# A transformer layer with a mixture of experts: weight slots reported free by halves, a ninth slot, the first turn by a diagonal matmul, and a bias moved from TensorE to VectorE

**Trace summary.** The page is one execution under the profiler, slowest core; times in us unless marked ns, Lnnn a source line. Parts: engine busy times, 40 slices in busy tenths (PEclk is TensorE's granted clock), DMA queues, the critical chain, the costliest instruction groups (busy, mean ns, idle before and its releaser), DMA issues.

```text
span 518.5 us, 7968 instructions
## 1 busy us (share of the span) xinstructions
PE 484.8 (94%) x3276; PEld 308.0 (59%) x3276; DVE 241.8 (47%) x393; ACT 176.3 (34%) x258; POOL 15.1 (3%) x29
## 2 busy tenths in 40 slices
PE   4999999999899999999897999999999897988993
PEld 2997998788687888888785434434343332423341
DVE  6767677576472447475368631423142220503143
ACT  2744555767570364245072201110120001200113
POOL 6500000000000000000000000000000000000000
PEclk9999999999996999999998999999999999999997
DMA  8994444440340290756978199999999999999922
GB/s 285 338 366 164 164 163 162 163 163 14 149 162 1 87 393 9 276 211 258 391 274 374 58 423 422 420 420 423 420 421 418 423 423 420 422 422 423 420 104 82
DMA packets 34236, 144.25 MB, mean 278 GB/s; under 512 B 2145, under 2 KB 4209, under 8 KB 21922
## 3 DMA queue, kind: packets, MB, share of 16 engines
q1 hardware_dynamic: 33666, 142.62, 69.8%
q0 software_dynamic: 544, 1.26, 0.8%
HBM read 142.83 MB, written 1.05 MB: 278 GB/s over the span
## 4 chain that ended last, share of the span: by engine, by line
PE 70%; DMA 15%; DVE 7%; ACT 5%; issue 2%; SPq 1%; DVEq 0%
PE bank L1387 28%; PE bank L1628 22%; DMA ring<-in_moe_w 14%; PE bank L1374 9%; PE bank L1639 2%; PE bank L1619 2%; DVE ring_lo L806 1%; DVE work L1299 1%; PE bank L1511 1%; ACT diff L624 1%; PE bank L1510 1%; ACT diff L622 1%; PE bank L1345 1%; SPq L415 1%; DMA work<-in_norm_mix_gain 1%
## 5 line engine op out<-in xcount | busy, mean ns | idle before, releaser
L1628 PE MATMUL bank<-ring,work 128*32 128x512 f32 x1536 | 170.4, 594 | 8.8 <-DMA ring<-in_moe_w 8.0
L1628 PEld LDWEIGHTS bank<-ring,work 128*32 128x32 f32 x1536 | 47.0, 110 | 117.1 <-issue 100.9
L806 DVE TENSOR_TENSOR ring_lo<-ring,w_hi 128x2048 fp32r<-128x2048 f32 x38 | 86.5, 2294 | 25.7 <-ACT w_hi L563 25.7
L563 ACT ACTIVATE w_hi<-ring 128x2048 fp32r<-128x2048 f32 x37 | 70.2, 1910 | 66.7 <-PE bank L1387 37.3
L1387 PE MATMUL bank<-w_hi,x_hi 128*128 128x512 f32 x144 | 40.4, 403 | 1.4 <-DVE work L853 1.4
L1299 DVE SCALAR_TENSOR_TENSOR work<-bank,st,work 128x512 f32<-128x512 f32 x8 | 9.0, 1127 | 67.1 <-PE bank L1628 67.1
L1387 PE MATMUL bank<-w_hi,x_lo 128*128 128x512 f32 x144 | 39.4, 396 | 0.0
L1387 PE MATMUL bank<-ring_lo,x_hi 128*128 128x512 f32 x144 | 39.2, 395 | 0.0
L1387 PEld LDWEIGHTS bank<-w_hi,x_hi 128*128 128x128 f32 x144 | 27.0, 192 | 8.2 <-issue 2.6
L1387 PEld LDWEIGHTS bank<-w_hi,x_lo 128*128 128x128 f32 x144 | 27.6, 192 | 6.0
L1387 PEld LDWEIGHTS bank<-ring_lo,x_hi 128*128 128x128 f32 x144 | 27.6, 192 | 5.9
(11 more groups left out here) (281 smaller groups left out, 583.6 us busy)
## 6 DMA issues: line engine op xcount, KB each, us to landing
ring<-in_moe_w SPq DMA_DIRECT2D x96, 1024.0 KB, 14.7
ring<-in_w_in SPq DMA_DIRECT2D x13, 2048.0 KB, 8.1
ring<-in_w_out SPq DMA_DIRECT2D x2, 2048.0 KB, 10.8
ring<-in_w_in SPq DMA_DIRECT2D x2, 1024.0 KB, 8.9
ring<-in_w_up_b SPq DMA_DIRECT2D x1, 2048.0 KB, 7.4
ring<-in_w_up_c SPq DMA_DIRECT2D x1, 2048.0 KB, 7.4
ring<-in_w_up_a SPq DMA_DIRECT2D x1, 2048.0 KB, 8.1
h_sb<-in_x SPq DMA_DIRECT2D x2, 512.0 KB, 3.8
```

Of the source, the lines that this page charges most:

```text
L563: act.activation(hi(q), raw(q), ACT.Copy).then_inc(w_hi_ready, 1)
L806: dve.tensor_tensor(lo(q), raw(q), hi(q).bitcast(F32), ALU.subtract).then_inc(w_lo_ready, 1)
L1628: ins = pe.matmul(bank[cols, dst, :], lhsT[:, k, first + j * STRIP:first + (j + 1) * STRIP], rhs[e][:, k, :], start=(k == 0), stop=(k == n ...
```

**Starting point.**

| what | value |
|---|---|
| time, median of 3 runs | 519.25 us (518.87 to 520.26) |
| the profiled execution: its own time / its span | 520.25 us / 518.5 us |
| PE busy | 484.8 us (94%) |
| DVE busy / ACT busy | 241.8 us (47%) / 176.3 us (34%) |
| DMA | 144.25 MB, mean 278 GB/s |
| the chain that ended last, by engine | PE 70%, DMA 15%, DVE 7%, ACT 5%, issue 2% |

**Task.**

```python
def rms_norm(x, g):
    return x * lax.rsqrt(jnp.mean(x * x, axis=-1, keepdims=True) + EPS) * g

# mixer
xn = rms_norm(x, norm_mix_gain)                 # 256 x 1024
proj = xn @ w_in                                # 1024 x 7168
# branch A: gMLP over chunks of 128 positions, 4 groups of 128 channels
u = gelu(u); v = rms_norm(gelu(v), g_v)
mixed = einsum('gts,bcsgd->bctgd', tril(w_s), v) + b_s.T[None, None, :, :, None]
y_a = u * mixed
merged = sum(sigmoid(gate_i) * (y_i @ w_up_i))  # i in A, B, C
h = x + merged @ w_out
# mixture of 16 experts, d_ff 512, two experts per token
t = rms_norm(h, norm_ffn_gain)
y = sum_e gate[:, e] * ((silu(t @ w1[e]) * (t @ w3[e])) @ w2[e])
out = rms_norm(h + y, final_gain)
```

**Change tried.**

1. Experts: the weight slots are reported free by halves (`w1_half`, `w3_half`, `w2_half`, then `w1_done`, `w3_done`, `y_done`), and each half is reloaded on its own. W3 of the left expert of a pass gets two slots in turn (slot 0 and the new slot 8), so that it is loaded two passes ahead. Slot 8 lies over tensors of the mixer that are dead by then, and is first filled during the mixer. The load of the final gain moves from the start to after the last W1.
2. Start: the transposition of x is a matmul of x with a diagonal of 1/rms, so it does the row scaling as well; the gain, one value per partition after the turn, is applied by the copies out of the banks. These are now eight of 256 columns each in place of four of 512, and the first projection waits for them one by one. Five matmuls on constants run ahead.
3. Branch A: the bias is loaded to all partitions, and VectorE adds it; the 8 one-row matmuls are gone.
4. `merged_turn(1)` goes ahead of `outs(1)`, and one `splits` goes behind its copy.

```diff
-    W1_SLOTS, W3_SLOTS, W2_SLOTS = ((7, 6), (2, 4)), (0, 3), (5, 1)
+    W1_SLOTS, W2_SLOTS, W3_LEFT, W3_RIGHT, LATE_SLOT = ((7, 6), (2, 4)), (5, 1), (0, 8), 3, 8
-    TIMELINE += [("outs", 0), ("outs", 1), ("merged_turn", 1), ("outs", 2), ("outs", 3)]
+    TIMELINE += [("outs", 0), ("merged_turn", 1), ("outs", 1), ("outs", 2), ("outs", 3)]
...
+            def load_half(b, slot, matrix, e, landed):
+                part = slice(b * 2048, (b + 1) * 2048)
+                sp.dma_start(slot_at(slot)[:, part], matrix[0, e].rearrange("(p k) n -> p (k n)", p=P)[:, part])\
+                  .then_inc(landed[b], 16)
+            def load_pair(b, slots, matrix, idx, landed):
+                for slot, e in zip(slots, idx):
+                    load_half(b, slot, matrix, e, landed)
             for i in range(NC):
+                if i == NC - 6:
+                    sp.wait_ge(a_ready, TT)
+                    for b in range(2):
+                        load_half(b, W3_LEFT[1], moe_w3, 2, w3_left_in[1])
...
-                sp.wait_ge(w1_done, 2 * m + 1)
-                load(W1_SLOTS[0], moe_w1, next_x, w1_in[0])
-                sp.wait_ge(w3_done, 2 * m + 1)
-                load(W3_SLOTS, moe_w3, this_y, w3_in)
-                sp.wait_ge(y_done, 4 * m + 2)
-                load(W2_SLOTS, moe_w2, this_y, w2_in)
-                (the same three again for the second pass of the round)
+                for y, two_on, next_one in ((0, next_x, this_y), (1, next_y, next_x)):
+                    n = 2 * m + y + 1
+                    sp.wait_ge(w1_half, n)
+                    load_pair(0, W1_SLOTS[y], moe_w1, two_on, w1_in[y])
+                    sp.wait_ge(w1_done, n)
+                    load_pair(1, W1_SLOTS[y], moe_w1, two_on, w1_in[y])
+                    sp.wait_ge(w3_half, n)
+                    load_half(0, W3_RIGHT, moe_w3, next_one[1], w3_right_in)
+                    sp.wait_ge(w3_done, n)
+                    load_half(1, W3_RIGHT, moe_w3, next_one[1], w3_right_in)
+                    sp.wait_ge(w2_half, n)
+                    load_pair(0, W2_SLOTS, moe_w2, next_one, w2_in)
+                    sp.wait_ge(y_done, 4 * m + 2 * y + 2)
+                    load_pair(1, W2_SLOTS, moe_w2, next_one, w2_in)
+                    for b in range(2):
+                        load_half(b, W3_LEFT[y], moe_w3, two_on[0], w3_left_in[y])
...
+            sp.wait_ge(w1_done, 2 * last + 1)
+            sp.dma_start(gain, final_gain.partition_broadcast(P)).then_inc(ld_final, 16)
...
             for g in range(4):
-                act.wait_ge(turned, g + 1)
-                act.activation(x_hi[:, 2 * g:2 * g + 2, :], bank[:, SC + g, :].rearrange("p (k t) -> p k t", t=T),
-                               ACT.Copy).then_inc(turn_taken_a, 1)
+            for k in range(KD):
+                act.wait_ge(turned, k // 2 * 2 + 2)
+                act.activation(x_hi[:, k, :], bank[:, SC + k // 2, k % 2 * T:(k % 2 + 1) * T], ACT.Copy,
+                               scale=col(MIX_GAIN + k)).then_inc(turn_taken_a, 1)
...
+            dve.tensor_scalar(rs_diags[:, 0, :], ident[:, :], col(RS), None, ALU.mult).then_inc(head_diag, 1)
...
-            dve.wait_ge(gain_spread, 2)
-            for a in range(TT):
-                dve.scalar_tensor_tensor(out=xn[:, a, :].rearrange("p (b n) -> p b n", b=2),
-                                         in0=h_sb[:, a, :].rearrange("p (b n) -> p b n", b=2), scalar=col(RS + a),
-                                         in1=bank[:, PJ:PJ + 2, :], op0=ALU.mult, op1=ALU.mult).then_inc(xn_ready, 1)
...
+                    mixed = (diffT if a else diff)[:, :, :].rearrange("p m n -> p (m n)")[:, 0:AW]
+                    dve.tensor_tensor(mixed, bank[:, TR + a, :], mix_bias[:, :], ALU.add).then_inc(a_biased, 1)
+                    dve.wait_ge(a_biased, a + 1)
                     dve.tensor_tensor(uT[:, :, a * P:(a + 1) * P], uT[:, :, a * P:(a + 1) * P],
-                                      bank[:, TR + a, :].rearrange("p (g t) -> p g t", t=P), ALU.mult)\
+                                      mixed.rearrange("p (g t) -> p g t", t=P), ALU.mult)\
...
-            for b in range(2):
-                pe.matmul(bank[:, PJ + b, :], ones[0:1, :], gain_row[:, b * CW:(b + 1) * CW], start=True, stop=True)\
-                  .then_inc(gain_spread, 1)
+            for i in range(5):
+                pe.matmul(bank[:, UP + 1, 0:T], ident[:, :], ones[:, :].unsqueeze(1).to_broadcast([P, 2, P]),
+                          start=True, stop=True)
+            pe.wait_ge(ld_gain, 16)
+            pe.transpose(bank[:, UP, 0:KD], gain_rows, ident[0:KD, 0:KD]).then_inc(gain_turned, 1)
             for a in range(TT):
-                pe.wait_ge(xn_ready, a + 1)
+                pe.wait_ge(head_diag, a + 1)
                 for k in range(KD):
-                    ins = pe.transpose(bank[:, SC + k // 2, (k % 2) * T + a * P:(k % 2) * T + (a + 1) * P],
-                                       xn[:, a, k * P:(k + 1) * P], ident[:, :])
+                    ins = pe.matmul(bank[:, SC + k // 2, (k % 2) * T + a * P:(k % 2) * T + (a + 1) * P],
+                                    h_sb[:, a, k * P:(k + 1) * P], rs_diags[:, a, :], start=True, stop=True)
...
-                        pe.matmul(dst, va[:, a, g * P:(g + 1) * P], wsT[:, g, :], start=True, stop=False)
-                        ins = pe.matmul(dst, ones[0:1, :], b_row[0:1, g * P:(g + 1) * P], start=False, stop=True)
+                        ins = pe.matmul(dst, va[:, a, g * P:(g + 1) * P], wsT[:, g, :], start=True, stop=True)
```

More of the change, by code:

```diff
@@ L182, in trunk @@
         wsT = at("wsT", [P, NG, P], V + 4 * AW, F32)
+        LATE = V + 8 * AW
+        late_slot = at("late_slot", [P, 4096], LATE, F32)
+        diff = at("diff", [P, 2, W3], LATE, F32)
+        diffT = at("diffT", [P, 2, W3], LATE + 8 * W3, F32)
+        c_mask = at("c_mask", [P, W3], LATE + 16 * W3, F32)
+        from_here = at("from_here", [P, P], LATE + 20 * W3, F32)
+        lam_in = at("lam_in", [P, 4, BQ], LATE + 20 * W3 + 4 * P, F32)
+        mix_bias = at("mix_bias", [P, AW], LATE + 20 * W3 + 4 * P + 16 * BQ, F32)
+        iota_i = at("iota_i", [P, T + J], LATE + 20 * W3 + 4 * P + 16 * BQ + 4 * AW, I32)
         h_hi = at("h_hi", [P, TT, D], WORK + 4 * 4096)
@@ L212, in trunk @@
         col_rows = late[:, 2 * T:6 * T].rearrange("p (i t) -> p i t", i=2)
+        router_tab = late[:, 6 * T:8 * T]
         scratch = work[:, 4096:5120]
         gated_up = scratch.rearrange("p (a n) -> p a n", a=TT)
-        gain_row = work[0:1, 0:D]
-        gain = sb("gain", [P, D])
+        gain_rows = work[0:KD, 0:P]
+        rs_diags = xn[:, :, 0:P]
         sub_gain = sb("sub_gain", [P, 1])
-        lam_in = sb("lam_in", [P, 4, BQ])
-        b_row = sb("b_row", [1, NG * P])
         rw = sb("rw", [P, KD, E])
@@ L242, in trunk @@
         gated = junk[:, 0:2 * T].rearrange("p (a j) -> p a j", a=TT)
-        rt = diff[:, :, :].rearrange("p m n -> p (m n)")[:, 0:20 * TT * E].rearrange("p (r n) -> p r n", n=TT * E)
+        rt = sb("rt", [P, 20, TT * E])
+        gain = ring[:, W1_SLOTS[0][0], 0:D]
         tab = sb("tab", [P, 96])
@@ L257, in trunk @@
         w1_in = [[sem(f"w1_in{n}{b}") for b in range(2)] for n in range(2)]
-        w3_in, w2_in = [sem(f"w3_in{b}") for b in range(2)], [sem(f"w2_in{b}") for b in range(2)]
+        w3_left_in = [[sem(f"w3_left_in{n}{b}") for b in range(2)] for n in range(2)]
+        w3_right_in, w2_in = [sem(f"w3_right_in{b}") for b in range(2)], [sem(f"w2_in{b}") for b in range(2)]
         ld_x = [sem(f"ld_x{a}") for a in range(TT)]
@@ L283, in trunk @@
         c_abs = sem("c_abs")
-        a_gelu, a_vn, a_mixed, a_ready = (sem(n) for n in ("a_gelu", "a_vn", "a_mixed", "a_ready"))
+        a_gelu, a_vn, a_mixed, a_biased, a_ready = (
+            sem(n) for n in ("a_gelu", "a_vn", "a_mixed", "a_biased", "a_ready"))
         gate_ready, up_done, up_taken, merged = (sem(n) for n in ("gate_ready", "up_done", "up_taken", "merged"))
@@ L301, in trunk @@
             sem(n) for n in ("sel", "gated", "counts_taken", "filled", "xg_a", "xg_d"))
-        w1_done, w3_half, w3_done = (sem(n) for n in ("w1_done", "w3_half", "w3_done"))
+        w1_half, w1_done, w3_half, w3_done, w2_half = (
+            sem(n) for n in ("w1_half", "w1_done", "w3_half", "w3_done", "w2_half"))
         cols_done, cols_ready, selT_ready, silu_ready, he_ready, he_turned, heT_ready = (
@@ L408, in _ @@
                 sp.dma_start(h_sb[:, a, :], x[0, a * P:(a + 1) * P, :]).then_inc(ld_x[a], 16)
-            sp.dma_start(gain_row, norm_mix_gain).then_inc(ld_gain, 16)
-            def load(slots, matrix, idx, landed):
-                for b in range(2):
[L413 to L417, removed]
+            sp.dma_start(gain_rows, norm_mix_gain.rearrange("a (k p) -> (a k) p", p=P)).then_inc(ld_gain, 16)
+            def load_half(b, slot, matrix, e, landed):
[5 more added lines that the diff above has]
```

(99 more changed lines are left out.)

53 lines of the change are left out of this document (23 added, 30 removed).

**Outcome.** The changed kernel took 502.39 us, median of 4 runs (501.6 to 503.06), against 519.75 us for the kernel before beside it (518.87 to 520.56). That is 17.4 us less. The profiled execution itself took 502.24 us, with a span of 500.5 us, 18.0 us less than the span of before. In a later series, with other runs of before beside it, the same kernel took 504.91 us against 520.44 us, ratio 0.9686 (0.9646 to 0.9726).

A forecast was written before the change was run, and what follows sets the result against it. TensorE was taken to bound the kernel nearly everywhere (484.8 of 518.5 us busy). Gains of 2.8 + 7.5 + 2 + 5 = 17.3 us gave 502 us, range 497 to 508.

The forecast's parts named there:

- the start: First projection: begins 3.5 us earlier, gives back 0.7 us waiting for eight VectorE copies; 2.8 us gained.
- branch A's bias: Branch A's mixing: half the matmuls go, saving 5 us, plus about 2.5 us of half-speed gate matmuls; 7.5 us.
- the output turn: Output turn: ScalarE and VectorE copies of 0.61 and 1.30 us, with TensorE idle, move behind `outs(1)`; 2 us.
- the experts' loads: Experts: of 8.0 us of TensorE waits for weights, 3 us were expected to stay; 5 us gained.
- the clock would stay up: Branch A's mixing: clock expected not to fall, sparing about 2.5 us of half-speed gate matmuls behind.
- the price of what is left: Branch A's mixing: the eight matmuls left, two records each, were to cost about 3.4 us.
- restart 3.5 us earlier: Experts: the weight stream was to restart half a W1 stage, 3.5 us, earlier.
- the queue would go dry in the first pass: Experts, first pass: W2's first half is released late, leaving the load queue dry for 3 to 4 us.
- its full worth: Experts: 2 MB more of weights already there at the restart, 5 us at 422 GB/s.
- The way to a slower time: Queue dry by 2 us in each of seven passes, branch A's clock falls, start gains nothing: about 523 us; slower 0.02.

**Why the prediction was right in time, and which of its terms missed.**

The forecast was 502 us, from four terms: the start 2.8 us, branch A's bias 7.5 us, the output turn 2 us, the experts' loads 5 us. It came out at 502.39 us (from 519.75 us, ratio 0.9645). The direction and the sum held, but not each term: the bias was worth more than forecast and one source of gain was missing, the start and the experts brought less in the first profile, and the misses cancelled. That the sum fits to half a microsecond is luck.

**The main cause of the gain is the bias.** Eight one-row matmuls that added branch A's bias are gone from TensorE, and VectorE adds it. With that edit alone, made in the kernel before, the kernel took 511.67 us against 521.85 us, ratio 0.9833 (0.9777 to 0.9889), and the stretch around the mixing shrank by 9.44 us, just as much as in the changed kernel. That is more than half of the 18.0 us by which the span fell. The term was forecast at 7.5 us. Right was that the clock would stay up once the one-row matmuls were gone: before, it fell to 0.50, which is 1.2 of 2.4 GHz, in the middle of the mixing, and stayed there into the gates, and in the changed kernel it is 1.00 throughout; the mixing took 1.78 us and the matmuls behind it 70.74 us in all six profiles without the one-row matmuls. The window behind the mixing, of the kernel before (the last three numbers are clock, DMA share and GB/s):

```profile
163.32:168.00 4.68, 4.68 (x11) 3.71 (x12) 2.89 (x2) 0.00 (x0) 0.00 (x0) 0.50 0.02 4
```

Wrong was the price of what is left: the forecast took 0.21 us a record (the trace shows two for each of these matmuls) from the mixed sequence, but without the one-row matmuls in between a record takes 0.11 us, so the mixing takes 1.78 us and not 3.4 us. The mean time of a record held only for the sequence in which it was measured.

An estimate splits the 9.4 us by a kernel in which the same one-row matmuls ran in groups of four in place of one by one. There the records took 0.135 us. So at full clock the alternation cost 2.4 us (32 records at 0.21 us, 6.7 us, less 4.3 us), the presence of the one-row matmuls another 2.5 us (4.3 less the 1.8 us of the mixing without them), and the clock the rest, some 4.5 us, of which 2.56 us lie behind the mixing (73.30 us in place of 70.74 us for the same 312 matmul records). A one-row matmul is no bargain for its one row: grouped, eight one-row records took 1.08 us and eight 128-row ones 1.09 us. By the Trainium skill, page "TensorE: Matmul & The Clock Gate", section "Why this matters for your kernels", a single matmul with 32 rows of contraction takes as long as one with 128. The trace agrees, with 1.08 us against 1.09 us, for one row. Why alternating costs more than grouping is not settled.

**The output turn**, in which the second half of the merged rows is turned ahead of a block of output matmuls and no longer behind it, was forecast at 2 us and measured 1.9 us (from the first turn of the merged rows to the end of the outputs, 31.39 us before and 29.49 us after). TensorE's wait of 1.7 us for the low parts is gone.

**The stretch of branches B and C** was not in the forecast at all, and brought 1.6 us. The change moved one split of weights on VectorE behind the copy that empties a projection bank. Before, TensorE waited 1.4 us for that copy at 131 us, and VectorE had been busy with a split of 2.29 us just ahead of it. This is the wait before:

```profile
PE bank L1387 <- DVE work L853: 1.4, 1, 1.4
```

It is there in the three kernels with the old order, in which the stretch took 99.4 to 99.5 us, and in none of the five profiles with the new order, in which it took 97.8 to 97.9 us. No run had this edit alone, so that it brought the 1.6 us is argued from the wait that it ends. The step that failed was to give the reordered copy no term, though the wait stood in the trace of before.

**The start** was forecast at 2.8 us (the projection 3.5 us earlier, 0.7 us given back to VectorE's eight copies) and brought 1.5 us between the two first profiles, but this number is not firm. The first copy of a projection began at 38.64, 40.41 and 40.84 us in three kernels with the old start, and at 37.13, 35.49, 35.93, 35.94 and 35.90 us in five with the new one; the means differ by 3.9 us. What varies is the speed of the first matmuls. This is the turn by the diagonal in the changed kernel, in its first profile and in its second:

```profile
6.88 5.64 PE L1407 MATMUL bank<-xn,h_sb 128*128 128x128 f32 x32 [0.33 <-DVE xn L861]
```

```profile
6.88 3.84 PE L1407 MATMUL bank<-xn,h_sb 128*128 128x128 f32 x32 [0.93 <-DVE xn L861]
```

The same 32 records took 5.64 us and 3.84 us, though the windows give a clock of 1.00 for both; in all four later profiles with the new start they took 3.84 us. In the old start the first 16 matmul records of the projection took 2.17 us in one profile and 3.78 us in the two others. For the first matmuls of an execution the durations told more here than the clock column. In the first profile the projection began at 12.28 us and in the later ones at 10.67 to 11.11 us, against 15.32 us: 3.0 us earlier, then 4.2 to 4.7 us, around the 3.5 us of the forecast. The projection itself took 24.8 us in all five profiles with the new start, and 23.3, 25.0 and 25.4 us with the old: 1.5 us are given back against the first of these, which is twice the 0.7 us, and none against the others. No run had the start edit alone, and its size remains open.

**The experts**, whose weight slots are now reported free and reloaded by halves and have a ninth slot, were forecast at 5 us and brought 3.6 us between the first two profiles, with waits of 3.5 us left where 3 us were forecast (4.9 us in the second profile). Here the reasoning failed in one step. It let the stream of weights restart 3.5 us earlier, half a W1 stage, once halves are reported. The SyncE rows of the load issues, of before and of after:

```profile
294.69 2.15 SPq L415 DMA_DIRECT2D ring<-in_moe_w  x4
```

```profile
279.30 0.35 SPq L427 DMA_DIRECT2D ring<-in_moe_w  x1
```

Counted from the first W1 matmul, the restart came at 7.6 us before and at 6.6 us after: 1.0 us earlier, though the first half had been read at 3.5 us. The queue was not ready. It first needs the plan of the experts, which VectorE writes, and then reads from it which experts to load:

```profile
273.66 0.19 DVE L1254 CAST plan<-plan_f 1x80 int32<-1x80 f32 x1
```

From this cast to the first issue passed 5.6 us, 5.6 us again in the second profile of the changed kernel, 5.2 us with the halves but without the ninth slot. Where a whole stage had to be read first it was 5.6 to 7.2 us, and before it was 6.6 us: with 5.6 us from the cast, the first load could have been issued 1.0 us sooner at most. That this time is the reading of seven values from the plan is argued from the program's order; no run took it away. By the Trainium skill, page "Runtime: NRT & Kernel Launch", section "Instruction fetch mechanics", a taken branch outside the fetched pages makes the sequencer fetch before it goes on. The queue enters its loop here, and no run separated this from the reads.

Right was that the queue would go dry in the first pass, before W2's first half is released, but this was taken at 3 to 4 us and cost less. Restarted at 6.6 us, the queue moved 399, 268 and 415 GB/s in the three windows from 293 to 302 us; restarted at 5.5 us, in the second profile, 287 and 224 GB/s in the two windows from 293 to 299 us. Against the full 422 GB/s that is, as an estimate, 1.3 us and 2.4 us of loading lost. So the later restart and the shorter dry stretch go together: restarted about 1 us earlier, the loads let the last wait end only 0.3 us earlier.

What the loads gained can be read apart from the clock. In the kernel before, TensorE waited twice in the last W3 stage that had to wait, 2.0 us at its start and 1.3 us in its middle, and its second half began 180.7 us behind the first W1 matmul. In the changed kernel the whole stage could begin at 173.7 us, so its second half, 3.5 us later, at 177.2 us: 3.5 us gained. The ninth slot had been taken at its full worth, 2 MB or 5 us. In variants of the changed kernel the last wait ended at 174.2 us with the halves alone, at 176.7 us with the ninth slot alone and at 175.5 us with neither, against 173.7 and 173.4 us with both. So the slot alone brought nothing here and the halves alone 1.3 us of the 1.8 to 2.1 us; this rests on one profile of each variant.

What follows the last wait depends on TensorE's clock. Behind that wait, of 1.7 us, the clock of the changed kernel was 1.00 in its first profile. In its second the wait was 3.4 us, the clock behind it 0.50 (1.2 of 2.4 GHz), and a stage of 7.0 us took 10.04 us. By the Trainium skill, page "TensorE: Matmul & The Clock Gate", section "HAM oscillation — how this bites in real kernels", a wait for data that is long enough drops TensorE to half rate, and the matmuls behind it start slow. The trace agrees with 0.50 behind the wait of 3.4 us, but shorter waits went both ways: behind those of 2.0 us in the kernel before the clock was 1.00, behind those of 1.9 us with the halves alone and with neither edit it fell to 0.50 and the stage took 8.81 us. A slow stretch ahead of the last wait cost nothing: in the first profile a wait of 1.8 us was followed by 4 us at 0.57 and in the second the clock stayed at 1.00 there, and yet the last wait ended at 173.7 and 173.4 us. By the whole stretch of the experts the term is therefore uncertain: 3.6 us in the first pair of profiles, but between the changed kernel with neither of the two load edits and with both 0.8 us (219.9 to 219.1 us) and 1.4 us of median (506.26 to 504.91 us).

The way to a slower time, 523 us, needed the queue to run dry in each of seven passes. It did so once, in the first; behind it the stream ran at over 400 GB/s. By the forecast's own terms its sum is not 523 us either: 519 us and 14 us for the seven passes, less 5 us for the bias and 2 us for the output turn, is some 526 us.

**What to carry to other kernels.**

Look first at what a tiny matmul does to those around it: eight one-row matmuls woven into eight full ones cost 9.4 us here, some 2.5 us of it by their own time and the rest by the alternation and by the half clock in and behind the mixing. VectorE, with half its time idle, took the addition over without any wait of TensorE. When slots are to be released earlier, check that the queue which loads them is waiting on the release at that moment, and not on a plan or its own preparation. Where a wait for data is left, read the clock behind it in more than one profile before a difference of 2 or 3 us is put down to an edit. When a copy changes its place in an engine's order, search the waits for that copy.

**What the runs showed of the hardware that was not expected.**

- At full clock, a 128-column float32 matmul record took 0.11 us among its like, 0.135 us with one-row matmuls grouped (eight records of one kind, then eight of the other), and 0.21 us with one-row ones in turn. In both sequences with one-row matmuls the clock fell (to 0.50 and 0.51), with TensorE shown busy throughout.
- A wait of 3.4 us for weights was followed by 4 us and more at a clock of 0.50. Waits of 1.7 to 2.0 us went both ways: behind one of 1.9 us a stage of 7.0 us took 8.81 us at a clock that fell to 0.50, behind ones of 1.7 and 2.0 us the clock stayed at 1.00.
- The same 32 records at the start of an execution took 5.64 us in one profile and 3.84 us in four, with a clock of 1.00 in the windows either way.
